# Small tensors regrouped by the time they die: one weight buffer waits for the pool's product, and a reduction moves ahead of two additions

### What is the reference?

```python
h = _rmsnorm(x, norm1[l])
proj = jnp.einsum('bsd,de->bse', h, w_in[l])
(u_pool, c_b, c_c, c_x, q, k, v, qi, ki, wi, gate_logits) = jnp.split(proj, pts, axis=-1)

a = _multiscale_pool(u_pool, pool_w[l], pool_scale[l])
bconv = _short_conv(c_b, c_c, c_x, conv_w[l])
q = _rmsnorm(q.reshape(B, S, ATTN_HEADS, HEAD_DIM), q_gain[l])
k = _rmsnorm(k.reshape(B, S, ATTN_HEADS, HEAD_DIM), k_gain[l])
v = v.reshape(B, S, ATTN_HEADS, HEAD_DIM)
qi = qi.reshape(B, S, IDX_HEADS, IDX_DIM)
wi = wi * (IDX_HEADS ** -0.5)
c = _sparse_attention(q, k, v, qi, ki, wi, topk).reshape(B, S, ATTN_WIDTH)

g = jax.nn.sigmoid(gate_logits.astype(jnp.float32)).reshape(B, S, N_BRANCH, D).astype(x.dtype)
merged = (g[:, :, 0] * jnp.einsum('bsp,pd->bsd', a, w_pool_out[l])
          + g[:, :, 1] * jnp.einsum('bsp,pd->bsd', bconv, w_conv_out[l])
          + g[:, :, 2] * jnp.einsum('bsp,pd->bsd', c, w_attn_out[l]))
x = x + jnp.einsum('bsd,de->bse', merged, w_o[l])

h2 = _rmsnorm(x, norm2[l])
f = jnp.square(jax.nn.relu(jnp.einsum('bsd,df->bsf', h2, w_ff1[l])))
x = x + jnp.einsum('bsf,fd->bsd', f, w_ff2[l])
```

### Which lines change?

Three parts. `own_sums` on VectorE moves ahead of the second and third additions of squares, `all_add` 2 and 3. The tensors under the late buffers are regrouped: `mask` and `qT`, which the last logits need, now lie together with `k_r` and `r_row2` under buffer `RAWS + 1`, while `nat`, `cst_late` and `dT` lie under buffer `RAWS + 2`. That buffer joins the ring at the unit behind which the pool's product stands, and its first load waits for that product and no longer for the last logits. `dT` leaves the area of buffer `RAWS + 3`.

```diff
--- before.py
+++ after.py
@@ -163,7 +163,7 @@
     at(dve, -1, ("ki_lo", 0), ("all_lo", 0), ("split_lo", 0), ("all_lo", 1), ("split_lo", 1), ("all_lo", 2),
        ("split_lo", 2), ("all_lo", 3), ("split_lo", 3), ("own_gain", 0), ("split_lo", 4), ("split_lo", 5),
        ("all_add", 1), ("split_lo", 6), ("split_lo", 7), ("gain", 0),
-       ("all_add", 2), ("all_add", 3), ("own_sums", 0))
+       ("own_sums", 0), ("all_add", 2), ("all_add", 3))
     early = 8
     at(act, HEAD, ("k_take", 0), ("ki_take", 0))
     k1 = ROW_AT["k", 1]
@@ -287,7 +287,8 @@
 OWN_RAWS = (RAWS - 2, RAWS - 1)
 KEYS_DONE = next(u for u, steps in PE_AFTER.items() if ("logits", PAIRS - 1) in steps) + 2
 PAIR_2_DONE = next(u for u, steps in PE_AFTER.items() if ("weigh", 2) in steps)
-LATE_FROM = (KEYS_DONE, KEYS_DONE, KEYS_DONE, LAST_OWN, PAIR_2_DONE)
+POOLED = next(u for u, steps in PE_AFTER.items() if ("pool_mm", 0) in steps)
+LATE_FROM = (KEYS_DONE, KEYS_DONE, POOLED, LAST_OWN, PAIR_2_DONE)
 
 
 def freed_behind(b):
@@ -412,18 +413,18 @@
         ss_junk = at("ss_junk", [P, S], F32, Z3 + 4 * KBY)
 
         r_row2 = at("r_row2", [P, S], F32)
+        mask = at("mask", [P, S], F32)
+        qT = at("qT", [P, HEADS, T], F32)
+        Z6 = top[0]
         nat = at("nat", [P, S], F32)
-        mask = at("mask", [P, S], F32)
-        Z6 = top[0]
-        qT = at("qT", [P, HEADS, T], F32)
         cst_late = at("cst_late", [P, C_N - C_LATE], F32)
-        top[0] = Z6 + 8 * KBY
+        dT = at("dT", [P, NW, T], F32)
 
         Z7 = top[0]
         own = at("own", [P, KT, TH], F32)
         bT = at("bT", [P, 4, T], F32)
         aT = at("aT", [P, NW, T], F32)
-        dT = at("dT", [P, NW, T], F32)
+        top[0] = Z7 + 8 * KBY
         raw += [at(f"raw{RAWS + i}", [P, 2, PIECE], F32, z) for i, z in enumerate((Z4, Z5, Z6, Z7, Z2 + 4 * KBY))]
         raw += under_split_x
 
@@ -550,6 +551,8 @@
                         await_small(sp, ("weigh", 2))
                     elif b == RAWS + 3:
                         await_unit(sp, LAST_OWN)
+                    elif b == RAWS + 2:
+                        await_small(sp, ("pool_mm", 0))
                     elif b >= RAWS:
                         sp.wait_ge(logit_ready, PAIRS)
                     elif b in OWN_RAWS:
```

### What does the profiler show before the change?

The page is one execution under the profiler, slowest core; times in us unless marked ns, Lnnn a source line. Parts: engine busy times, 40 slices in busy tenths (PEclk is TensorE's granted clock), DMA queues, the critical chain, the costliest instruction groups (busy, mean ns, idle before and its releaser), DMA issues.

```text
span 860.7 us, 7298 instructions; the slowest of 8 cores (850.1 to 860.7 us)
## 1 busy us (share of the span) xinstructions
PE 726.3 (84%) x3116; PEld 323.5 (38%) x3116; DVE 148.0 (17%) x247; ACT 133.5 (16%) x217; POOL 9.4 (1%) x19
## 2 busy tenths in 40 slices
PE   3999999999999999999999998666666666666666
PEld 2842526365445656665743332111111111111111
DVE  3852636401111214242110000000000000000000
ACT  3842122220113224231210000000000000000000
POOL 0000001110000000000000000000000000000000
PEclk9889988998888998898898888999999999998999
DMA  8999998989999899769999999999999999999995
GB/s 240 323 337 346 340 333 278 299 270 319 296 316 315 292 294 286 244 213 314 344 335 340 339 334 340 339 343 338 338 342 343 343 335 339 341 341 340 339 341 195
DMA packets 38192, 272.05 MB, mean 316 GB/s; under 512 B 4240, under 2 KB 4496, under 8 KB 5520
## 3 DMA queue, kind: packets, MB, share of 16 engines
q1 hardware_dynamic: 38160, 271.58, 94.9%
HBM read 271.04 MB, written 0.52 MB: 316 GB/s over the span
## 4 chain that ended last, share of the span: by engine, by line
PE 56%; DMA 40%; DVE 2%; ACT 1%; issue 0%; SPq 0%; ACTq 0%; DVEq 0%
DMA raw<-w 39%; PE banks L786 29%; PE banks L805 7%; PE banks L807 7%; PE banks L806 7%; DMA raw<-xT 2%; PE banks L769 1%; DVE all_sq L1130 1%; PE banks L655 1%; PE banks L706 1%; PE banks L671 0%; PE banks L684 0%; PE banks L692 0%; PE banks L716 0%; DVE all_lo L1123 0%; DVE ms_sum L1090 0%
## 5 line engine op out<-in xcount | busy, mean ns | idle before, releaser
L786 PE MATMUL banks<-raw,f_st 128*64 128x512 f32 x512 | 128.2, 626 | 70.1 <-DMA raw<-w 70.1
L786 PE MATMUL banks<-raw,h2T 128*64 128x512 f32 x512 | 125.6, 625 | 45.8 <-DMA raw<-w 45.8
L786 PE MATMUL banks<-raw,own 128*64 128x512 f32 x608 | 156.4, 651 | 0.2 <-ACT sig L964 0.2
L805 PE MATMUL banks<-all_hi,w_hi 128*128 128x512 f32 x256 | 108.7, 425 | 0.1
L806 PE MATMUL banks<-all_hi,w_lo 128*128 128x512 f32 x256 | 106.8, 417 | 0.0
L807 PE MATMUL banks<-all_lo,w_hi 128*128 128x512 f32 x256 | 106.7, 417 | 0.0
L786 PEld LDWEIGHTS banks<-raw,f_st 128*64 128x64 f32 x512 | 32.4, 140 | 164.4 <-DMA raw<-w 125.5
L786 PEld LDWEIGHTS banks<-raw,h2T 128*64 128x64 f32 x512 | 33.7, 141 | 131.9 <-DMA raw<-w 80.1
L786 PEld LDWEIGHTS banks<-raw,own 128*64 128x64 f32 x608 | 41.9, 146 | 84.4 <-issue 84.1
L805 PEld LDWEIGHTS banks<-all_hi,w_hi 128*128 128x128 f32 x256 | 53.1, 208 | 20.6 <-issue 9.6
L1141 DVE TENSOR_TENSOR w_lo<-raw,w_hi 128x512 fp32r<-128x512 f32 x64 | 40.7, 687 | 105.0 <-ACT w_hi L928 104.9
(11 more groups left out here) (182 smaller groups left out, 358.7 us busy)
## 6 DMA issues: line engine op xcount, KB each, us to landing
raw<-w SPq DMA_DIRECT2D x251, 1024.0 KB, 18.0
raw<-xT SPq DMA_DIRECT2D x4, 1024.0 KB, 16.0
raw<-w SPq DMA_DIRECT2D x3, 512.0 KB, 29.1
h_own<-xoT SPq DMA_DIRECT2D x1, 640.0 KB, 22.3
cst_late<-cst SPq DMA_DIRECT2D x1, 640.0 KB, 9.7
x_res<-xres SPq DMA_DIRECT2D x1, 512.0 KB, 9.8
out<-y SPq DMA_DIRECT2D x2, 256.0 KB, 14.4
cst<-cst SPq DMA_DIRECT2D x1, 168.0 KB, 7.5
```

The lines of the kernel that those rows point to most:

```text
L786: mm = pe.matmul(acc_bank(name)[T * half:T * half + T, :], stationary(name, k), raw_of(("unit", u))[:, s, S * half:S * half + S], start=i ...
L805: pe.matmul(o, wh, all_hi[:, k, :], start=first, stop=False)
```

### How long did it take before?

| what | value |
|---|---|
| time, median of 2 runs | 863.94 us (863.92 to 863.96) |
| the profiled execution's own time | 862.76 us |
| its span, slowest core | 860.7 us (cores 850.1 to 860.7) |
| granted TensorE clock, median of the cores of each die | 0.932, 0.942 |
| TensorE busy | 726.3 us, 84% |
| TensorE busy in 50 to 345, 345 to 387, 387 to 519, 519 to 820 us | 294.79, 42.00, 130.45, 196.12 us |
| DMA busy share in the same stretches | 0.94, 0.72, 1.00, 1.00 |
| VectorE, ScalarE, GpSimd busy | 148.0, 133.5, 9.4 us |
| bytes moved by the DMA engines | 272.05 MB, 316 GB/s in the mean |
| the chain that ended last | TensorE 56%, DMA 40%, VectorE 2%, ScalarE 1% |
| the chain between 519 and 861 us | weight loads 91.9% |

### Did it help?

The edit hardly moved the run time (-0.3%).

| what | before | after |
|---|---|---|
| median | 864.86 us (32 runs) | 862.24 us (33 runs) |
| ratio, 95% interval | | 0.997 (0.9958 to 0.9982) |
| span of the profiled execution | 860.7 us | 858.3 us |
| mean over the 8 cores: last logits begin | 381.7 us | 380.4 us |
| landed on each core when they begin | 114.54 MB | 115.59 MB |

The ratio is 2.6 us of 864.9, with an interval of 1.6 to 3.6 us. All cores agree to the last digit on what has landed when the last logits begin. Executions that took over 1.5% longer, with cores of a die at a lower clock, are in the medians, but in no ratio, interval or mean of this document.

The account below looks back on a forecast made before the run. TensorE was taken to bound 50 to about 519 us, weight loads the rest; 863.9 - 3.1 (buffer) - 0.2 (earlier sums and loads) gave about 860.6 us, likeliest 861, range 859 to 864 us.

Parts of the forecast that it names:

- Where the end is set: From 519 us: weight bytes landed when the DMA engines last idle, all nine ring buffers full, set the end.
- the forecast's 3.1 us: In the load-bound stage: one more landed buffer, 1.05 million bytes at 338 GB/s, saves 3.1 us.
- How long the buffer is there: From the pool's product at 188.9 us to the last logits at 384.4 us: a tenth buffer circulates some 195 us.
- TensorE gains nothing on the way: While the tenth buffer circulates before the last logits: TensorE gains nothing, since it does not starve.
- The queue doesn't run dry: Loads issued at 395 to 425 us land 13.4 us later; a queue shortened by 3 us should not run dry.
- The reduction, put at 0.2 us: Own tokens' sums, near 46 to 49 us: moved earlier, with two earlier loads, they save 0.2 us.
- two loads go out some 8 us earlier: Early stage with DMA engines busy anyway: SyncE issues two loads some 8 us earlier, within the 0.2 us.
- The feared losses: Between 190 and 387 us: delayed loads or lower clock; a 4 us stall cancels the gain, ending about 865 us.

### Why was the prediction right?

**The main cause.** The changed kernel is 2.6 us faster (interval 1.6 to 3.6 us; 3.7 us, 2.1 to 5.3, in a second series, at a granted clock of 0.98 and more) because one more weight buffer of 1.05 MB is full when the DMA engines stand idle for the last time, at about 385 us. When the last logits begin, all eight cores of the kernel before had received exactly 114.54 MB and all eight of the changed one 115.59 MB. From 390 us the DMA share is 1.00 at 338 GB/s until 820 us in both, and the chain of waits ends in weight loads: 1.05 MB less to load is 3.1 us. In the second series two kernels that both have the reduction moved, and differ only in whether a tenth buffer is in use at the last idle stretch, lie 3.0 us apart (± 1.0, mean span of all cores). The moved reduction is a second, smaller cause, which grows with TensorE's clock (below).

The chain of waits of the changed kernel at its end (start, us, what):

```profile
719.51 98.92 DMA raw<-w x3
818.42 0.04 issue
818.47 1.33 PE banks L789 x5
819.80 31.51 DMA raw<-w
```

In the trace of before the load that ends this chain lands at 853.78 us (821.32 + 32.46), here at 851.31 us (819.80 + 31.51). The gain of 2.5 us stands there, 470 us behind the start of the last logits. In these two profiles the last logits also begin 1.3 us earlier in the changed kernel, so that the pair by itself doesn't separate the buffer from that; the bytes and the second series do.

**Where the end is set.** The forecast reasoned that bytes landed at the last idle stretch of the DMA engines set the end, and that the same stretch sees all ring buffers full. The runs bear out both; that the ring is full there shows in the bytes, which in both kernels are the same on all cores to the last digit and differ by one whole buffer. Between 519 and 861 us weight loads are 97.0% of the chain of the kernel before (the 91.9% in its table is their share from 500 us on). With a ring of seven buffers in place of nine up to the last logits, 112.44 MB had landed and the kernel was 5.7 us slower than before (3.8 to 7.5; the same rule gives 6.2), though TensorE was busy without a break ahead of them. The time from the last logits to the end was 487.5, 480.5 and 476.8 us with seven, nine and ten buffers, about 3.5 us a buffer; the forecast's 3.1 us is a little below that, and the intervals of the times hold both. The mean spans of all executions give 3.0 to 3.5 us a buffer.

**How long the buffer is there.** The forecast named some 195 us in which a tenth buffer circulates, but gave them no price. That was right to leave out. With the tenth buffer joining only 50 us ahead of the last logits the kernel was 4.7 us faster than before (3.0 to 6.4). With the tenth buffer joining at the pool's product and a buffer taken out again ahead of the last idle stretch, 114.54 MB had landed, as before, and it was as fast as with the reduction moved alone (0.9986 and 0.9988 of before). Only the number at the last idle stretch counts.

**TensorE gains nothing on the way.** Right: it is busy for 42.00 of 42 us in 345 to 387 us in both kernels. The Trainium skill, in Perfetto Trace Analysis, section Identifying Performance Opportunities (Optimization Strategy), says that a kernel may have several regimes with different limiting engines, and that repeated bubbles on the engine that should be saturated can point to too little SBUF for the next tile. The trace agrees on the regimes: TensorE is busy for 42.00 of 42 us in the one and for 196.12 of 301 us in the next, 519 to 820 us of the kernel before, where the DMA share is 1.00. The bubbles are another case here. They are on the DMA engines (share 0.54 and 0.16), which do not bound the stage in which they fall, and yet one more buffer there was worth its bytes in the next stage.

**The queue doesn't run dry.** The forecast took it that loads which land 13.4 us behind their issue can spare 3 us. In the changed kernel it is 13.0 us at the median and the DMA share from 390 us on is 1.00. Of the 1.05 MB gained, 1.0 MB is still there 200 us behind the last logits (182.33 for 181.29 MB, means over the cores) and 0.90 MB after 440 us.

**The reduction, put at 0.2 us.** TensorE's 0.20 us wait for it is gone and its product starts at 48.56 us and no longer at 48.78 us. The forecast had two loads go out some 8 us earlier. It was 6 us: SyncE issued them from 48.72 us on before. In the changed kernel they were out by 43.82 us, right behind the load at 41.98 us. Then it met the next wait. Its waits between 30 and 60 us before, and then after:

```profile
SPq L561 <- ACT all_sq L921: 9.8, 3, 6.9
SPq L577 <- PE banks L793: 8.2, 4, 3.3
SPq L558 <- DVE ms_sum L1090: 6.1, 1, 6.1
```

```profile
SPq L580 <- PE banks L796: 13.7, 4, 8.7
SPq L564 <- ACT all_sq L924: 9.2, 3, 6.6
```

The columns are us in total, times, longest us. The 6.1 us behind the reduction became 5.5 us more behind TensorE: the next buffer wasn't free.

The price of 0.2 us held only for the granted clock of the forecast's trace, 0.81 in 30 to 48 us. In the second series, at a clock of 1.00 there, TensorE was done with its matmuls sooner: with the buffer but without the moved reduction it waited 1.9 us for the reduction on all eight cores, and with it moved 0 to 0.9 us for the additions. Two kernels with the reduction moved and nine buffers at the last logits were 1.1 ± 0.8 and 1.5 ± 0.9 us shorter than before in mean span. In the first series its share of the 2.6 us wasn't measured apart.

**The feared losses.** A stall of TensorE or a lower clock from the new order of waits didn't come: SyncE waited 0.7 us for the pool's product, TensorE not at all, and the granted clock was 0.91 for 0.90 in 50 to 345 us and 0.89 for 0.90 in 345 to 387 us. The sum was close: 3.3 us forecast, 2.6 us measured (1.6 to 3.6), and 3.7 us in the second series, where the reduction gave more. The forecast time of 860.6 us lies 1.6 us under the measured 862.24 us, and 0.9 us of that is the starting point: 863.9 us from two runs, where the median of 32 is 864.86 us.

The Trainium skill, in HBM Reference, section Specifications (TRN2), gives about 358 GB/s for each core when the two of a pair stream. Here, in the first series, all eight cores stream at 338 to 340 GB/s, some 5 to 6% under it; by 358 GB/s a buffer would be an estimated 2.9 us. The measurement decides.

### What carries over to other kernels?

Where a stage that the compute engine bounds is followed by one that the loads bound, find the last stretch in which the DMA share dips. In this kernel a buffer that was there in that stretch was worth its bytes over the rate at the end, once, however long it had been there: one that joined 50 us ahead of the last logits gave as much as one that joined at the pool's product. By the same reasoning one that comes free behind the stretch is worth nothing, which no run here tried. So sort small tensors by whether they die ahead of it. Bytes landed at that point are a sharp measure, equal on the cores to within 0.06 MB where a buffer is 1.05 MB, while the times need dozens of runs for 3 us. And a wait read from one trace is priced for the clock of that trace: 0.2 us at 0.81 became 1.9 us at 1.00.

### What did the runs show of the hardware?

With a mean granted clock of 0.99 and more in place of 0.93 to 0.95 the last logits came 25 us earlier (381.7 us before in the first series, 356.5 us with only the reduction moved in the second), and the mean span was 18.5 us shorter (837.6 for 856.1 us), though the last 340 us wait for loads. The median time of the kernel before fell by 21 us (843.88 for 864.86 us). So most of what a faster TensorE saves ahead of the last idle stretch reaches the end, as that stretch ends when TensorE frees buffers. The two series may have run on different chips, and a difference between chips isn't separated from the clock.

The DMA rate behind the dips didn't rise with TensorE's clock: it was 338 to 340 GB/s in 390 to 820 us at a granted clock of 0.95 to 0.97, and 332 to 338 GB/s in 390 to 800 us in the second series. For the 157.5 MB left behind the last logits, 339 and 335.5 GB/s make an estimated 5 us, most of the 6.7 us by which that part is longer there (481.1 for 474.4 us). Whether the clock or the chip makes the lower rate is open.

TensorE's granted clock was 0.81 on all eight cores in 30 to 48 us of both traces of the first series, and 1.00 in the changed kernel of the second.
